# Output tiles of the attention branch split around the recurrence's group norm, VectorE's gatings moved behind the centrings, and no identity turns

**Profiler page.** How to read it: one execution, slowest core, us unless ns; L and a number is a source line. 1 busy time by engine, 2 the same in 40 slices (tenths; PEclk the granted TensorE clock), 3 DMA queues, 4 the chain that set the end, 5 groups by cost and what they waited for, 6 DMA issues and landing times.

```text
span 1040.6 us, 26825 instructions
## 1 busy us (share of the span) xinstructions
PE 996.3 (96%) x11006; PEld 915.6 (88%) x11006; DVE 522.0 (50%) x1193; ACT 445.0 (43%) x983; POOL 361.6 (35%) x318
## 2 busy tenths in 40 slices
PE   5999999999999989998898999999999999999997
PEld 4899999899997666776787999999999999999996
DVE  5500000078006666666547746888888887800003
ACT  4443323354345444554432345555555555711112
POOL 2164344342332433600251255323334233133340
PEclk9999999999999999999999999999999999999999
DMA  9986656334411000002332542142342432232212
GB/s 356 394 277 232 247 198 207 111 126 147 136 45 59 14 14 13 14 24 75 127 96 85 161 163 81 42 120 82 90 112 81 114 88 77 76 111 85 83 57 86
DMA packets 118183, 122.33 MB, mean 118 GB/s; under 512 B 5397, under 2 KB 102849, under 8 KB 115657
## 3 DMA queue, kind: packets, MB, share of 16 engines
q1 hardware_dynamic: 112864, 111.86, 33.1%
q10 hardware_dynamic: 5224, 9.10, 2.7%
HBM read 108.33 MB, written 15.23 MB: 119 GB/s over the span
## 4 chain that ended last, share of the span: by engine, by line
PE 86%; DVE 6%; ACT 4%; issue 2%; POOL 1%; ACTq 1%; DVEq 0%; POOLq 0%
PE ps L1879 61%; PE ps L2493 21%; PE ps L2239 1%; DVE s_sb L1490 1%; PE ps L2139 1%; DVE Pb L1461 1%; ACT x_sq L852 0%; DVE xn L1301 0%; POOL w_lo L668 0%; DVE XX L1471 0%; DVE y_sb L1862 0%; POOL w_lo L820 0%; ACTq L838 0%; PE ps L2028 0%; PE ps L2526 0%
## 5 line engine op out<-in xcount | busy, mean ns | idle before, releaser
L668 POOL TENSOR_TENSOR w_lo<-w_raw,w_hi 128x2048 fp32r<-128x2048 f32 x23 | 105.8, 4602 | 228.2 <-ACT w_hi L862 211.7
L1879 PE MATMUL ps<-hh,w_hi 128*128 128x274 f32 x832 | 175.9, 294 | 1.5 <-DVE hl L1311 0.7
L1879 PE MATMUL ps<-hl,w_hi 128*128 128x274 f32 x832 | 172.8, 290 | 1.0 <-DVE al L1821 1.0
L1879 PE MATMUL ps<-hh,w_lo 128*128 128x274 f32 x832 | 173.2, 290 | 0.0
L1879 PEld LDWEIGHTS ps<-hh,w_hi 128*128 128x128 f32 x832 | 131.5, 189 | 11.6 <-issue 9.9
L1879 PEld LDWEIGHTS ps<-hl,w_hi 128*128 128x128 f32 x832 | 131.5, 189 | 1.2 <-DVE al L1821 1.2
L1879 PEld LDWEIGHTS ps<-hh,w_lo 128*128 128x128 f32 x832 | 131.6, 190 | 0.8 <-issue 0.8
L814 POOL TENSOR_TENSOR ws_lo<-w_raw,ws_hi 128x512 fp32r<-128x512 f32 x63 | 80.6, 1294 | 144.9 <-DVE ps L1739 130.4
L2493 PE MATMUL ps<-th,ws_hi 128*128 128x274 f32 x336 | 97.5, 290 | 0.0
L2493 PE MATMUL ps<-tl,ws_hi 128*128 128x274 f32 x336 | 97.4, 290 | 0.0
L2493 PE MATMUL ps<-th,ws_lo 128*128 128x274 f32 x336 | 97.1, 289 | 0.0
(11 more groups left out here) (430 smaller groups left out, 2251.1 us busy)
## 6 DMA issues: line engine op xcount, KB each, us to landing
w_raw<-in_w_ffn_in SPq DMA_DIRECT2D x44, 512.0 KB, 4.7
w_raw<-in_w_in SPq DMA_DIRECT2D x42, 512.0 KB, 5.2
ada_l<-in_w_ada SPq DMA_DIRECT2D x16, 1024.0 KB, 6.2
ada_w<-in_w_ada SPq DMA_DIRECT2D x8, 1024.0 KB, 13.8
w_raw<-in_w_ffn_out SPq DMA_DIRECT2D x16, 384.0 KB, 4.0
w_raw<-in_w_ffn_out SPq DMA_DIRECT2D x16, 320.0 KB, 3.2
g_d<-gst SPq DMA_DIRECT2D x16, 274.0 KB, 2.4
gring<-g_d SPq DMA_DIRECT2D x16, 274.0 KB, 3.0
```

What stands on the lines that cost most here:

```text
L668: pool.tensor_tensor(w_lo[:, s, 0:cols], w_raw[:, s, 0:cols], w_hi[:, s, 0:cols].bitcast(F32), ALU.subtract).then_inc(lo_done, 1)
L1879: return pe.matmul(out, lhsT, rhs, start=start, stop=stop)
```

**Timings so far.**

- median of 3 runs: 1045.48 us (1043.44 to 1045.65)
- the profiled execution's own time: 1042.38 us
- its span in the trace: 1040.6 us
- TensorE matmul busy: 996.3 us (96%)
- VectorE busy: 522.0 us (50%)
- ScalarE busy: 445.0 us (43%)
- GpSimd busy: 361.6 us (35%)
- chain that ended last: TensorE 86%, VectorE 6%, ScalarE 4%
- granted TensorE clock, whole run: 0.998 of full speed

**Task.**

```python
    y, S = wkv7_scan(r_h, heads(decay), k_h, v_h, kk, a, f32(S0))
    mean = jnp.mean(y, axis=-1, keepdims=True)
    var = jnp.mean(jnp.square(y - mean), axis=-1, keepdims=True)
    y = (y - mean) * lax.rsqrt(var + GN_EPS) * f32(gn_g).reshape(hshape) + f32(gn_b).reshape(hshape)
    y = y + jnp.sum(r_h * k_h * f32(r_k), axis=-1, keepdims=True) * v_h
    return y.reshape(B, T, D_RWKV).astype(zx.dtype) * g, S
...
    merged = gates[..., :D_MODEL] * (o_a @ w_out_attn) + gates[..., D_MODEL:] * (o_b @ w_out_rwkv)
```

**Modification.** Attention tiles 4 and 5 are computed in two halves (two steps of k each): the second half of tile 4 now lies between the last state part and the first mean, the second half of tile 5 behind the last mean. Tile 6 moves behind the sums of squares, tile 7 behind the second spread, and both groups of identity turns go. VectorE's multiplications of tiles 4 to 7 move to fit; its four gatings go behind the centrings, two before the reciprocal and two behind it; and in the branch's loop each low part goes ahead of the next block's addition, with tile 7's multiplication behind the second block's addition.

```diff
--- before.py
+++ after.py
@@ -1623,8 +1623,6 @@
             for m in range(HP):
                 y = zs[:, 2 * HP + m, :]
                 dve.wait_ge(y_mm, m + 1)
-                if m == HP - 1:
-                    attn_part(4)
                 q = 2 * (m % 3)
                 link(tt(y[:, 1 + L:1 + T], y[:, 1 + L:1 + T], ps[:, q, L:T], ALU.add))
                 tt(y[:, 1 + S0:1 + W], y[:, 1 + S0:1 + W], ps[:, q + 1, 0:TS], ALU.add).then_inc(y_done, 1)
@@ -1633,32 +1631,39 @@
                 y = zs[:, 2 * HP + m, 1:W + 1]
                 dve.wait_ge(ysq, m + 1)
                 stt(y, y, p1(GG + m), gates[:, m, :], ALU.mult, ALU.mult)
+            attn_part(4)
             dve.wait_ge(gates_in, GATES_IN + 16)
             for m in range(HP):
                 y = zs[:, 2 * HP + m, 1:W + 1]
-                if m == HP - 1:
-                    for k in range(HP - 1):
-                        gated(k)
-                    attn_part(5)
                 dve.wait_ge(mean_mm, m + 1)
                 stt(halves(y), pair((m + 1) % 3), -1.0 / DH, halves(y), ALU.mult, ALU.add).then_inc(yc_done, 1)
-            gated(HP - 1)
-            attn_part(6)
+            attn_part(5)
+            gated(0)
+            gated(1)
             dve.wait_ge(var_mm, HP)
             link(sts(ss8b[:, :], ps[0:DH, 4, 0:H], 1.0 / DH, GN_EPS, ALU.mult, ALU.add))
             dve.reciprocal(ss8b[:, :], ss8b[:, :]).then_inc(var8, 1)
-            attn_part(7)
-            for m in range(HP + 1):
-                if m < HP:
-                    y, o = zs[:, 2 * HP + m, 1:W + 1], sqy[m]
-                    dve.wait_ge(gate_mm, HP + m + 1)
-                    link(tt(halves(o[:, :]), pair(2 * (m % 2)), halves(y), ALU.mult))
-                    dve.wait_ge(own_gated, OWN_GATED + m + 1)
-                    tt(o[:, :], o[:, :], zs[:, HP + m, 1:W + 1], ALU.add).then_inc(ob_f32, 1)
+            gated(2)
+            gated(3)
+            attn_part(6)
+
+            def normed_half(m):
+                y, o = zs[:, 2 * HP + m, 1:W + 1], sqy[m]
+                dve.wait_ge(gate_mm, HP + m + 1)
+                link(tt(halves(o[:, :]), pair(2 * (m % 2)), halves(y), ALU.mult))
+
+            def branch_low(m):
+                dve.wait_ge(obh_done, m + 1)
+                tt(obl[:, m, :], sqy[m][:, :], obh[:, m, :].bitcast(F32), ALU.subtract).then_inc(ob_done, 1)
+            for m in range(HP):
+                normed_half(m)
                 if m:
-                    dve.wait_ge(obh_done, m)
-                    tt(obl[:, m - 1, :], sqy[m - 1][:, :], obh[:, m - 1, :].bitcast(F32), ALU.subtract)\
-                        .then_inc(ob_done, 1)
+                    branch_low(m - 1)
+                dve.wait_ge(own_gated, OWN_GATED + m + 1)
+                tt(sqy[m][:, :], sqy[m][:, :], zs[:, HP + m, 1:W + 1], ALU.add).then_inc(ob_f32, 1)
+                if m == 1:
+                    attn_part(7)
+            branch_low(HP - 1)
 
 
             def merged_low(i):
@@ -2372,7 +2377,7 @@
             for m in range(HP):
                 q = 2 * (m % 3)
                 if m == 3:
-                    attn_tile(4)
+                    attn_tile(4, 0, 2)
                     pe.wait_ge(y_done, 1)
                 for c in range(1, NCH):
                     for e in range(2):
@@ -2382,16 +2387,17 @@
                     ins = mm(ps[part[e], q + 1, 0:TS], SS[part[e], NCH + 1, m, :], zs[part[e], m, 1 + S0:1 + W])
                 ins.then_inc(y_mm, 1)
 
+            attn_tile(4, 2, 4)
             for m in range(HP):
                 if m == 3:
-                    attn_tile(5)
+                    attn_tile(5, 0, 2)
                     pe.wait_ge(yc_done, 1)
                 pe.wait_ge(y_done, min(m + 2, HP))
                 b = 2 * ((m + 1) % 3)
                 for h in range(2):
                     ins = mm(ps[:, b + h, 0:H], bones[:, :], zs[:, 2 * HP + m, 1 + h * H:1 + (h + 1) * H])
                 ins.then_inc(mean_mm, 1)
-            attn_tile(6)
+            attn_tile(5, 2, 4)
             pe.wait_ge(yc_done, 2)
             for m in range(HP):
                 pe.wait_ge(ysq, m + 1)
@@ -2399,9 +2405,8 @@
                     ins = mm(ps[32 * h:32 * h + 32, 4, 0:H], ind[:, m, :], sqy[m][:, h * H:(h + 1) * H],
                              m == 0, m == HP - 1)
                 ins.then_inc(var_mm, 1)
-            attn_tile(7)
+            attn_tile(6)
             pe.wait_ge(yc_done, HP)
-            idle_turns(0, 10)
             pe.wait_ge(rs8, 1)
             pe.wait_ge(rw_consts, 3)
 
@@ -2414,9 +2419,10 @@
 
             def rwkv_tile(i, k0=0, k1=HP):
                 wide_tile(i, U_OB, T_OB, 1 + 2 * (i % 2), obh, obl, k0, k1)
-            for m in range(3):
-                spread(m)
-            idle_turns(2, 8)
+            spread(0)
+            spread(1)
+            attn_tile(7)
+            spread(2)
             for k in range(HP):
                 pe.wait_ge(ob_done, k + 1)
                 rwkv_tile(0, k, k + 1)
```

**Estimate beforehand.** The prediction took TensorE to bound the stretch: 4.8 us removed less 1.8 new gives 3.0, stepping through the queues 4.0; it took 3.5 us off, for 1042.0 us, range 1039.4 to 1044.4.

**Outcome.** Faster: a run takes 0.51% less time than it did.

The kernel after takes 1039.29 us (median of 6 runs, 1038.46 to 1039.89), the kernel before 1044.18 us (6 runs, the three of the table ahead among them, 1042.19 to 1045.65). The ratio is 0.9949, with a 95% interval of 0.9933 to 0.9964: faster by 5.3 us (3.8 to 7.0); the two medians are 4.9 us apart.

A forecast was written before the change was run, and what follows sets the result against it.

The forecast's parts named there:

- TensorE bounds this stretch, and what is saved reaches the end: Group-norm stretch: waits run through TensorE's matmuls, 30 us of unbroken matmuls follow, so savings should reach the end.
- The stepping through TensorE's and VectorE's queues: Stretch after the change: tile 6 ends near 557.1, last of first two branch tiles near 570.7 instead of 574.7; gains 4.0 us.
- The sum of waits: TensorE in the stretch: 4.8 us of lost time removed, 1.8 us of new waits and switches, 3.0 us gained.
- two switches of 0.1 us: TensorE after the change: two more switches between tiles, costing about 0.1 us each.
- The first gating is stretched by GpSimd's subtraction: VectorE before tile 6: first gating some 1.5 us longer under GpSimd's subtraction, which runs until 550.8 us.
- The ten turns cost 1.18 us, the eight and the wait behind them 1.3 us: TensorE's identity turns: ten run although the square root is done; eight, plus 0.29 us waiting, follow the third spread.
- Half an attention tile under the last addition and half a tile under the last centring: TensorE during VectorE's last addition and last centring: useful matmuls, half a tile (1.6 us) under these steps.
- taking 3.5 us: Gain for the whole change, chosen where adding up gave 3.0 us and stepping through the queues 4.0 us.

**Why the forecast was right in its mechanism and wrong in its size.**

The main cause of the gain is that TensorE's lost time in the group-norm stretch is gone: waits of 1.22, 1.13 and 0.29 us for VectorE, and 18 useless identity turns. VectorE does its gatings later, so that it frees the pair for tile 6 in time, and attention matmuls that had to be done in any case lie under VectorE's steps. The stretch, from the first state part to the first gated branch tile, fell from 36.13 to 32.38 us in the two profiled executions, and all that follows is unchanged (466.5 us in both). On top comes a loss that the kernel before suffers in some executions: the granted clock falls to half behind one of those waits.

- *"TensorE bounds this stretch, and what is saved reaches the end":* the second half is right, by those 466.5 us. The first held in part for the kernel before, whose chain alternates between TensorE and VectorE; in the kernel after the chain runs through VectorE and ScalarE from 552.69 to 569.66 us.
- *The stepping through TensorE's and VectorE's queues:* right. Tile 7 was to run from 559.1 to 562.2 us, the first branch matmul to start near 562.8; less the 0.46 us by which this execution began the stretch later, tile 7 starts at 558.9, and the branch at 562.8. I had 4.0 us from the steps and 3.0 us from adding up waits, and took 3.5; the trace has 3.75. The sum of waits was too low because the new ones, put at about 0.5 us each before tile 7 and the last two branch blocks, are 0.24, 0.19 and 0.32 us (with two switches of 0.1 us they were to be 1.7 us, where the sum has 1.8).
- *"The first gating is stretched by GpSimd's subtraction":* right. It took 2.44 us while GpSimd's 128x2048 subtraction ran. With the gatings alone moved behind the centrings, in the kernel before, none took over 0.79 us, TensorE no longer waited before tile 6, and the stretch was 34.78 us: 1.35 us of the 3.75. The three centrings ahead of it, with one input from PSUM, took 2.10 us together under the same subtraction, 0.7 us each. The Trainium skill, "SBUF — State Buffer", section "Who interferes with whom", says that a VectorE instruction with two SBUF inputs contends with a GpSimd instruction that reads SBUF. The trace agrees: the gating reads two SBUF tiles.
- *"The ten turns cost 1.18 us, the eight and the wait behind them 1.3 us":* wrong as prices. Put back into the kernel after, both groups cost 0.48 us of the stretch, because VectorE's chain sets the end there and TensorE has gaps under it, which the turns fill first. Taken out of the kernel before alone, they made it slower, 1.0013 (1.0003 to 1.0022), although the first branch matmul came 0.9 us earlier: the granted clock stood at 0.50 from 565 to 572 us.
- *Half an attention tile under the last addition and half a tile under the last centring:* with tiles 4 and 5 whole again the kernel after loses 0.62 us. By difference, the new places of tiles 6 and 7 and VectorE's order in the branch hold the remaining 1.3 us (3.75 - 1.35 - 0.48 - 0.62); that was not run by itself, and parts need not add up. Each part rests on one profile.
- *The step that failed* is the last: taking 3.5 us, worked out from one profiled execution of 1042.38 us with the clock at 1.00, off the median of three runs, 1045.48 us, as if every timed execution were like the profiled one. That median itself was 1.3 us above the 1044.18 us of six runs, and the gain by the ratio is 5.3 us (3.8 to 7.0), by the medians 4.9. The missing term is the clock. In a second profile of the same kernel it stood at 0.50 for over 3 us behind the wait of 1.13 us before the third spread, and the stretch took 36.95 us. With useless transposes put into both large waits, and nothing else, the kernel before became 2.4 us faster (0.9977, 0.9963 to 0.9992), its stretch 36.12 us, as in the first profile, its clock there 1.00. The change fills the same waits with useful work, so it should get this too: the 1.1 us (medians) to 1.6 us (ratio) that the profiled pair doesn't show lie inside the 0.8 to 3.9 us of that run. That is an inference from another kernel; the pair's own interval starts at 3.8 us, next to the 3.75.

The mean granted clock of the timed executions, taken over the whole kernel, agrees with this. Of 26 executions of the kernel before, the seven at 0.993 or 0.994 took 1044.98 to 1046.35 us, the six at 0.998 took 1042.17 to 1042.86 us. With the waits filled all 12 lay at 0.997 or 0.998; the six of the kernel after lay at 0.996 to 0.999. The fastest executions of the two kernels, 1042.19 and 1038.46 us, are 3.7 us apart, as the traces are.

The Trainium skill, "TensorE: Matmul & The Clock Gate", section "What's actually happening", says that the level of the gate was measured as one of two only, never between them. The windows of 1 us agree: 1.00 or 0.50, values between, such as 0.90 or 0.56, only at the start and the end of a fall.

What stays open: where the clock fell in the timed executions, of which only the mean is known. It falls elsewhere too: in four of the eight profiles, that of the kernel after among them, it was at 0.50 for about 3 us between 24 and 29 us, ahead of the change. These four begin the stretch at 537.89 to 538.82 us, the other four at 537.64 to 537.94 us. Not all scatter is the clock: from the unbroken matmuls that start near 58 us to the stretch the eight profiles took 479.8 to 480.6 us at a granted clock of 1.00.

**What to carry to other kernels.**

Where TensorE waits for a chain of VectorE steps, cut the independent matmul work into pieces that fit those waits, and move VectorE's work that nobody waits for behind the steps that someone does. Don't price a filler by its length: see whether the wait behind it is set by another engine, and whether the filler is what keeps the clock up. Look at the chain again after the change: here VectorE sets the end of the stretch now, so a further gain has to come from its steps. One profile is one execution; where timed runs of a kernel scatter by 0.3% and a stretch of it has waits of about 1 us, compare the mean granted clock of these runs, take a second profile and look at the granted clock there, microsecond by microsecond. Take a gain worked out from a profile off that execution's own time, not off a median of others.

**What the hardware showed that I had not expected.**

- The granted clock can fall behind quite short waits: to 0.50 for over 3 us in one of two profiles of the same kernel, the longest single waits in the stretch being 1.24 and 1.13 us; and from 565 to 572 us in the kernel before without its identity turns, with waits of 1.23, 1.35 and 1.31 us.
- At 0.50 a pair of 274-column matmuls took 0.66 us for 0.42 us, and eight transposes 1.91 us for 1.09 us (the fall to 0.50 lies inside them).
- Sixteen transposes of an identity, placed in two waits of over 1 us, made the kernel before 0.23% faster (0.9977, 0.9963 to 0.9992).
